# Passing the barrier behind the expert stage while its last scatter is in flight

## The diff under test

SyncE hosts the barrier "passed" first, then waits for the scatters, issues the four loads of `y_in` and raises a new semaphore, `rows_landed`. GpSimd arrives at the barrier without waiting for its gathers and scatters; it makes these waits, and one for `rows_landed`, only ahead of a further pass, inside the branch.

```diff
@@ semaphores of a pass, cleared at the barrier "passed"
-    rows_ready = sem("rows_ready")
+    rows_ready, rows_landed = sem("rows_ready"), sem("rows_landed")
@@ SyncE, end of experts_pass
                 load_ssm_weights((l + 1) % DEPTH)
+                host(sp, "passed", [range(pass_first, pass_last + 1), go["pass"]])
                 sp.wait_ge(scattered, 16 * PAIRS)
                 for t in range(TT):
                     sp.dma_start(y_in[:, t, :], y_moe.rearrange("(t p k) d -> t p (k d)", p=P, k=2)[t]).then_inc(y_in_s[t], 16)
-                host(sp, "passed", [range(pass_first, pass_last + 1), go["pass"]])
+                sp.sem_inc(rows_landed, 1)
@@ GpSimd, end of experts_pass
                     scatter(q)
-                for i in range(2):
-                    g.wait_ge(gathered[i], 16 * (PAIRS // 2))
-                g.wait_ge(scattered, 16 * PAIRS)
                 meet(g, "passed")
@@ GpSimd, ahead of a further pass
                     with g.If(most_chosen > ps * SLOTS):
 
+                        for i in range(2):
+                            g.wait_ge(gathered[i], 16 * (PAIRS // 2))
+                        g.wait_ge(scattered, 16 * PAIRS)
+                        g.wait_ge(rows_landed, 1)
                         reset_dma_sems()
                         meet(g, "pass")
```

## The computation

```python
for l in range(DEPTH):                       # DEPTH = 2
    ...
    x = _layernorm(DN_ALPHA * x + merged @ w_o[l], ln_gain[l, 0], ln_bias[l, 0])
    x = _layernorm(DN_ALPHA * x + _moe(x, router_w, router_bias, moe_w_gate[l], moe_w_up[l], moe_w_down[l]),
                   ln_gain[l, 1], ln_bias[l, 1])

def expert_block(args):                      # inside _moe, one block of rows of one expert
    xi, e = args
    hdn = jax.nn.silu(xi @ w_gate[e]) * (xi @ w_up[e])
    return hdn @ w_down[e]
```

## Where the time went without the edit

| | |
|---|---|
| median of 3 runs | 2393.17 us |
| profiled execution | 2393.59 us |
| its span | 2391.8 us |
| TensorE busy | 2112.4 us (88%) |
| VectorE busy | 870.1 us (36%) |
| ScalarE busy | 548.3 us (23%) |
| GpSimd busy | 577.4 us (24%) |
| chain that ended last | PE 65%, DMA 29%, DVE 3%, issue 1%, ACT 1% |

### Its profile

One profiled execution on the slowest core, in us unless ns is written; L12 is line 12 of the kernel. 1 busy time (PEld: TensorE's weight loads), 2 busy tenths in 40 slices (PEclk: granted clock), 3 DMA queues, 4 the chain that ended last, 5 costly groups with the idle time before them and its releaser, 6 DMA issues.

```text
span 2391.8 us, 25138 instructions
## 1 busy us (share of the span) xinstructions
PE 2112.4 (88%) x9208; PEld 1110.3 (46%) x9208; DVE 870.1 (36%) x1981; ACT 548.3 (23%) x1127; POOL 577.4 (24%) x514
## 2 busy tenths in 40 slices
PE   7999999989979888788399999999999798877873
PEld 4677666634443333332146766665445343322321
DVE  4466676633331111110345566766323211100103
ACT  2544444400010000000124444444000110000002
POOL 1656556500000000000035655564000000000000
PEclk9999999999969999999789999999999799999996
DMA  7131221351669999999632212223516699999995
GB/s 209 36 98 40 67 71 45 133 210 39 280 252 425 425 426 426 426 425 425 242 81 67 67 40 71 71 71 120 219 72 277 259 425 426 425 426 425 427 419 201
DMA packets 146977, 555.37 MB, mean 232 GB/s; under 512 B 40720, under 2 KB 85520, under 8 KB 121232
## 3 DMA queue, kind: packets, MB, share of 16 engines
q1 hardware_dynamic: 137616, 536.73, 56.7%
q0 software_dynamic: 9216, 16.80, 1.9%
HBM read 530.41 MB, written 39.85 MB: 238 GB/s over the span
## 4 chain that ended last, share of the span: by engine, by line
PE 65%; DMA 29%; DVE 3%; issue 1%; ACT 1%; SPq 0%; POOLq 0%; DVEq 0%; ACTq 0%
PE psum L823 14%; PE psum L993 11%; DMA sb<-in_moe_w_up 9%; DMA sb<-in_moe_w_down 9%; DMA sb<-in_moe_w_gate 9%; PE psum L790 7%; PE psum L882 7%; PE psum L913 5%; PE psum L830 3%; PE psum L754 3%; PE psum L702 2%; PE psum L878 2%; PE psum L696 2%; PE psum L745 1%; PE psum L778 1%
## 5 line engine op out<-in xcount | busy, mean ns | idle before, releaser
L993 PE MATMUL psum<-sb 128*64 128x512 f32 x3072 | 719.6, 625 | 141.2 <-DMA sb<-in_moe_w_gate 70.4
L993 PEld LDWEIGHTS psum<-sb 128*64 128x64 f32 x3072 | 224.2, 143 | 612.6 <-issue 425.8
L1045 ACT COPY sb<-psum 128x512 f32<-128x512 f32 (+5 forms) x452 | 215.8, 521 | 859.8 <-PE psum L1016 333.3
L823 PE MATMUL psum<-sb 128*128 128x512 f32 x768 | 344.5, 595 | 0.0
L1612 DVE TENSOR_TENSOR sb<-sb,psum 128x512 f32<-128x512 f32 x32 | 22.0, 688 | 591.7 <-PE psum L993 591.7
L823 PEld LDWEIGHTS psum<-sb 128*128 128x128 f32 x768 | 141.0, 190 | 158.3 <-issue 158.3
L882 PE MATMUL psum<-sb 128*128 128x512 f32 x384 | 173.9, 608 | 11.5 <-DVE sb L1483 5.1
L790 PE MATMUL psum<-sb 128*128 128x192 f32 x1024 | 176.0, 328 | 0.0
L790 PEld LDWEIGHTS psum<-sb 128*128 128x128 f32 x1024 | 165.2, 190 | 12.1 <-issue 12.1
L1783 POOL DMA_INDIRECT sb<-x_mid,row_x x32 | 32.8, 1025 | 556.4 <-DVE row_x L1596 528.9
L1136 ACT ACTIVATE sb<-sb 128x128 f32<-128x128 f32 (+2 forms) x192 | 107.6, 561 | 80.6 <-DVE sb L1394 78.2
(11 more groups left out here) (272 smaller groups left out, 2509.1 us busy)
## 6 DMA issues: line engine op xcount, KB each, us to landing
sb<-in_moe_w_gate SPq DMA_DIRECT2D x64, 2048.0 KB, 36.2
sb<-in_moe_w_up SPq DMA_DIRECT2D x64, 2048.0 KB, 37.1
sb<-in_moe_w_down SPq DMA_DIRECT2D x64, 2048.0 KB, 36.3
sb<-in_w_in SPq DMA_DIRECT2D x16, 1536.0 KB, 6.4
sb<-in_w_in SPq DMA_DIRECT2D x24, 512.0 KB, 5.9
gates_d<-sb SPq DMA_DIRECT2D x48, 256.0 KB, 2.0
sb<-gates_d SPq DMA_DIRECT2D x6, 2048.0 KB, 9.5
sb<-in_ssm_w_glu SPq DMA_DIRECT2D x8, 1024.0 KB, 8.2
```

The source lines that it names most:

```text
L823: mm = pe.matmul(psum[:, b, :], w_gate[:, k, j * P:(j + 1) * P], xT[:, k, :], start=(k == 0), stop=(k == KD - 1))
L993: mm = pe.matmul(psum[half, ebank[stage], :], lhs[:, k, half], w[:, i].rearrange("p k n -> p (k n)")[:, first(k):first(k) + BANK], start=( ...
L1045: copy = lambda o, i: act.copy(o, i)
```

## Measured

New time over old: 0.9983, so close to no change.

| | before | after |
|---|---|---|
| median of 20 runs | 2393.62 us | 2388.38 us |
| lowest to highest | 2387.72 to 2394.94 us | 2384.95 to 2392.34 us |
| profiled execution, its span | 2393.59, 2391.8 us | 2385.93, 2384.1 us |

The ratio of the times, after to before, is 0.9983, with a 95% interval of 0.9976 to 0.9990: 4.1 us less, between 2.4 and 5.7. The medians differ by 5.2 us. The gain is real, and under 0.3%.

The account below looks back on a forecast made before the run. The prediction took a serial chain (scatter, GpSimd's drain, barrier, VectorE's branch) to bound each expert stage's end; savings of 3.1 and 3.6 us sum to 6.7 us, giving 2386.5 us, range 2380 to 2394.

Parts of the forecast that it names:

- The path: End of both layers' expert stage: a serial chain with nothing overlapping; weight streaming before and the tail behind stay untouched.
- first step that failed: GpSimd's drain before the barrier: still 2.71 us with the scatter in flight, so GpSimd arrives 3.68 us after the issue.
- The rival way that the prediction named: GpSimd's drain at the barrier waits for the scatter in flight: no gain, 2393.5 us; no chance of its own given.
- second step that failed: Tail's row loads: leave SyncE no earlier than before, at 1164.0 us, land near 1169, before VectorE is ready at 1171.0.
- a term mis-sized: VectorE's "issue" between barrier and tail: 6.88 us in the first layer, only starting earlier.
- an extra: VectorE's branch "issue" gets shorter by beginning before the loads fill the queues: up to 2 us more per layer.
- the forecast of 3.1 and 3.6 us a layer: GpSimd reaches the barrier after each layer's last scatter earlier: 3.1 us in the first layer, 3.6 us in the second.

## Looking back

### Why the time lay in the range while the way to it was partly wrong

**The total.** Predicted were 2386.5 us, 6.7 less than before, in a range of 2380 to 2394; measured were 2388.38, with a gain of 4.1 us (2.4 to 5.7). The time lies in the range, which also held no change at all; the forecast gain lies above the measured interval. Two steps of the way failed and one term was too long, and their errors partly cancel: that the total came near is in part luck.

**The main cause, as measured.** Counted from the landing of the last scatter, the tail starts 2.43 us sooner in the first layer and 1.99 us in the second: 4.4 us, of which 0.5 us is lost again at the barrier between the layers, against 4.1 us timed (ratio 0.9983, 0.9976 to 0.9990). Two things make it. The barrier opens 1.43 us sooner, since a part of GpSimd's drain now runs while the scatter is in flight (the drain ends 1.36 us behind the landing, before 2.79). And VectorE's way through its skipped branch takes 4.8 and 5.5 us in place of 7.1 and 7.0, since the loads of `y_in` no longer run ahead of it. Together that would be 3.8 and 3.0 us. The rest is lost to the loads of `y_in`, which leave 1.6 us later and then take 6.2 and 6.6 us in place of 4.8 to the first landing, and so became what the tail waits for.

**The path.** The prediction took the end of the expert stage for a serial chain of scatter, drain, barrier, branch and tail, and held that nothing else would give or take. The chain is right, and the second layer's tail is 26.5 us from the first addition to the end in both kernels. But behind the first layer's tail SyncE's jump back in the loop over the layers took 4.8 us in place of 3.7, and that cost 0.5 us at the barrier there.

**The drain, first step that failed.** It was said that the drain would cost the same 2.71 us while the scatter is in flight, so that GpSimd would arrive 3.7 us behind the start of the scatter. It arrived 4.2 and 5.7 us behind it. The drain waits for the scatter: with a drain put behind each scatter, those started in its flight ended at most 0.22 us behind a landing that came 10 to 11.8 us after the start. The rival way that the prediction named, a drain that waits for the scatter in flight, is thus what the chip does; but it was priced at no gain, and the 2.7 us turned out to be cost piled up over the stage, about half of which was worked off during the flight (1.36 us of it were left behind the landing). In the kernel before none of it could.

**The loads, second step that failed.** They were said to leave no later than before, near the landing, and not to be last. SyncE hosts the barrier ahead of them, and the barrier opened 1.7 us behind the landing; so they left 1.64 us behind it. They also took 1.5 and 1.8 us longer to the first landing. The first load ended the wait in both layers, 1.4 us behind VectorE's readiness in the first and 1.0 in the second.

**The branch, a term mis-sized.** It stood in the sum with its old 6.88 us, with a shorter one mentioned only as an extra. It was 2.4 and 1.6 us shorter. That hid part of the two misses: against the forecast of 3.1 and 3.6 us a layer stand 2.4 and 2.0.

**Neither part alone.** With SyncE's new order alone the kernel took 2392.52 us (ratio 0.9998, 0.9989 to 1.0007): the branch shrank to 5.2 and 5.4 us, but the barrier opened as late as before and the loads 3.07 us behind the landing, so the tail gained 1.0 and 0.4 us. With GpSimd's waits removed alone it took 2393.61 us (ratio 1.0003, 0.9994 to 1.0012): the four issues of the loads, ahead of the barrier on SyncE, held it until 2.4 us behind the landing, and the branch took 7.2 and 6.8 us again. With both parts and no drain on GpSimd it took 2386.48 us (ratio 0.9973, 0.9964 to 0.9983), with the barrier passed 0.15 us behind the start of the scatter, and the loads, still the last to be waited for, leaving at its landing.

**What the branch waits for.** "Issue" in the chain is no explanation. The DMA view of exactly the stretch between VectorE's branch and the instruction behind it (queue, kind: packets, MB, share of 16 engines) shows, for the kernel before:

```profile
DMA packets 370, 2.69 MB, mean 395 GB/s; under 512 B 43, under 2 KB 43, under 8 KB 43
...
q1 hardware_dynamic: 364, 2.63, 98.2%
q14 instruction: 5, 0.04, 2.0%
```

and for its first 3.3 us alone, with no line of instruction packets:

```profile
q1 hardware_dynamic: 188, 1.41, 100.9%
```

For the kernel without GpSimd's drain the whole stretch shows:

```profile
DMA packets 241, 0.41 MB, mean 125 GB/s; under 512 B 94, under 2 KB 94, under 8 KB 236
...
q0 software_dynamic: 124, 0.15, 17.4%
q1 hardware_dynamic: 112, 0.22, 17.0%
q14 instruction: 4, 0.03, 3.1%
```

Both have instruction fetches in them. In the one the loads fill 98% of the DMA engines' time and it lasts 7.1 us; in the other the scatter (q0) and other transfers (q1) fill 17% each and it lasts 3.4 us. The fetch packets on q14 took 0.3 to 0.6 us each in both, but the first of them started 3.4 to 3.8 us behind VectorE's branch in the two kernels whose loads ran ahead of it (the one before, and the one with GpSimd's waits removed alone), 2.3 to 2.8 us where the loads were issued together with it, and 1.0 us without the drain. So most of the difference lies ahead of the packets, not in them. That these packets are VectorE's is not told by the view. Nor is every skipped branch slow: ScalarE, branching within 0.05 us of VectorE, was at its next instruction after 0.43 to 0.45 us in every kernel. The Trainium skill, in "Runtime: NRT & Kernel Launch", section "Instruction fetch mechanics", says that a taken branch to a target outside the fetched window makes the engine wait for a DMA fetch of the target; these views agree, with 4 or 5 fetch packets in the gap. In "DMA: Bandwidth & Descriptors", section "Queues, rings and completion order", it says that a DMA engine alternates between queues packet by packet, which could slow both sides. Here the branch took 3.4 to 7.2 us, by how far the loads were ahead of it, and the first load took 4.7 to 4.8 us to landing when it left 2.4 us or more ahead of the branches, 6.2 to 7.2 us when it left within 0.1 us of them, and 5.0 and 5.4 us when it left 4.5 and 3.9 us behind them. The four loads together were not slowed: from the first issue to the last landing they took 15.8 and 14.9 us before and 14.7 and 15.0 after. So it is the first landing that comes late, the one that VectorE waits for. That single packets wait for each other is not shown.

### What to carry to other kernels

A GpSimd drain waits for its indirect DMAs and settles a cost that has piled up since the last drain: where a barrier comes right behind the last scatter, have the engine arrive without the drain if nothing needs it, or drain in idle time ahead (one execution only: the barrier opened 0.4 us behind the landing, in place of 1.7). VectorE's skipped branch over the body of a whole pass cost 3.4 us and more, and up to 7.2 us with bulk loads in the queues, while instruction packets were fetched; how it goes with the size of the body was not varied. So look at it, and let the engines branch ahead of the loads. And price the two sides of such a change together: here each alone could not be measured, since the other at once became the last to be waited for.

### What the runs showed of the hardware that was not expected

- GpSimd's drain lasts 2.68 us behind 32 indirect DMAs that have all landed, and 0.21 us behind two: some 0.08 to 0.1 us for each, an estimate from the two.
- A drain started with the scatter in flight ended 0.07 or 0.08 us behind the landing with one undrained indirect DMA, 0.12 with two, 0.22 with four, and 1.36 us behind it with 32, in the two layers of two kernels, though the scatter's flight was 2.6, 2.8, 3.8 and 4.3 us long in them.
- VectorE's time through the same skipped branch, both layers: 3.39 / 3.65 us when it was over before the loads of `y_in` were issued, 4.77 / 5.48, 5.16 / 5.41 and 5.32 / 5.60 with the loads issued at the same time, 7.24 / 6.81 and 7.11 / 7.04 with them issued 2.4 and 3.1 us ahead.
- Two executions can differ by 3.4 us through two spells of 3.4 us each at TensorE's lower clock in a stretch of 40 us in which it was busy for 34.
